# Three of four products of x and the last norm's weights on GpSimd instead of VectorE, behind block one's feed-forward

### What does this kernel compute?

```python
# end of block one
x = x + gt2[:, None, :] * swiglu(modulate(rmsnorm(x, g_ffn[l]), sh2, sc2), w_ffn_in[l], w_ffn_out[l])
...
return rmsnorm(x, g_final)

# start of block two
h = modulate_2(rmsnorm_2(x, ffn1_norm[l]), sh1, sc1)
x = x + FFN_RES_WEIGHT * g1[:, None, :] * swiglu_2(h, ffn1_w_in[l], ffn1_w_out[l])
```

### What was edited?

GpSimd multiplies pieces 0, 1 and 2 by the weights at the head of `twice_norm`, each when that piece of x is there. VectorE multiplies piece 3 and counts it on a semaphore of its own, `xg_last`, and ScalarE and VectorE wait for the two semaphores accordingly. The row of weights is waited for by GpSimd as well.

```diff
             def twice_norm():
 
+                pool.wait_ge(fin_in, 16)
+                for j in range(3):
+                    cs = slice(512 * (j % 2), 512 * (j % 2) + 512)
+                    pool.wait_ge(x_piece, j + 1)
+                    nc.gpsimd.tensor_tensor(yF[j], X[:, j // 2, cs], finrow[0][:, cs], ALU.mult).then_inc(xg_piece, 1)
                 for t in range(TT):
...
                         if f == 0:
-                            act.wait_ge(xg_piece, j + 1)
+                            if j < 3:
+                                act.wait_ge(xg_piece, j + 1)
+                            else:
+                                act.wait_ge(xg_last, 1)
                             run(at(32 + 2 * j, 512), xg[:, t, cs], ACT.Square, scale=float(D) ** -0.5,
...
-                        if f == 0:
-                            dve.wait_ge(x_piece, 4 * f + j + 1)
-                            tt(yF[j], X[:, t, cs], finrow[0][:, cs], ALU.mult).then_inc(xg_piece, 1)
+                        if f == 0 and j == 3:
+                            dve.wait_ge(x_piece, 4)
+                            tt(yF[j], X[:, t, cs], finrow[0][:, cs], ALU.mult).then_inc(xg_last, 1)
 
             def scaled_rows():
 
-                dve.wait_ge(xg_piece, 4)
+                dve.wait_ge(xg_piece, 3)
+                dve.wait_ge(xg_last, 1)
```

More of the change, by code:

```diff
@@ L397, in build @@
         xg_piece = sem("xg_piece")
+        xg_last = sem("xg_last")
         sq_piece = sem("sq_piece")
@@ L1279, in _ @@
                 act.wait_ge(frs_done, 2 + t + 1)
-                act.wait_ge(xg_piece, 4 + t + 1)
+                act.wait_ge(xg_piece, 3 + t + 1)
                 run(XN[:, t, 512:D], xg[:, t, 512:D], scale=rstd[:, 14 + t:15 + t]).then_inc(out_act, 1)
```

### What did one profiled run look like?

How to read it: one execution, slowest core, us unless ns; L and a number is a source line. 1 busy time by engine, 2 the same in 40 slices (tenths; PEclk the granted TensorE clock), 3 DMA queues, 4 the chain that set the end, 5 groups by cost and what they waited for, 6 DMA issues and landing times.

```text
span 1136.4 us, 18424 instructions
## 1 busy us (share of the span) xinstructions
PE 1099.3 (97%) x7660; PEld 991.4 (87%) x7660; DVE 820.3 (72%) x924; ACT 571.8 (50%) x733; POOL 73.0 (6%) x143
## 2 busy tenths in 40 slices
PE   2999999999999999999999999999999999999997
PEld 2899989999999888888788888889999997888885
DVE  1578695886677777777888877888777777655555
ACT  2495453544434554444653544456655546444453
POOL 4000000100000000000300000011000001000001
PEclk8999999999999999999999999999999999999999
DMA  9934556788856587877578788748965654655550
GB/s 282 312 111 146 188 167 199 234 279 259 292 196 209 187 296 244 294 258 256 185 261 297 251 266 276 240 158 252 287 192 184 222 181 132 220 186 186 191 195 37
DMA packets 180258, 250.25 MB, mean 220 GB/s; under 512 B 4859, under 2 KB 147390, under 8 KB 180062
## 3 DMA queue, kind: packets, MB, share of 16 engines
q1 hardware_dynamic: 171550, 216.92, 58.2%
q0 software_dynamic: 8640, 32.38, 8.5%
HBM read 248.23 MB, written 1.05 MB: 219 GB/s over the span
## 4 chain that ended last, share of the span: by engine, by line
PE 86%; DVE 6%; ACT 3%; issue 2%; SPq 2%; DMA 1%; POOL 0%; POOLq 0%; DVEq 0%; ACTq 0%
PE twin L1287 84%; DVE wlo L1911 2%; DVE arena L1919 2%; ACT whi L864 1%; ACT arena L864 1%; DMA arena<-in_w_ada 1%; DVE arena L1911 1%; DVE X L1911 1%; PE twin L1627 1%; SPq L515 1%; SPq L561 0%; DVE arena L1915 0%; ACT A_both L864 0%; PE twin L1747 0%; PE twin L1421 0%
## 5 line engine op out<-in xcount | busy, mean ns | idle before, releaser
L1287 PE MATMUL twin<-A_both,whi 128*128 128x256 f32 (+1 forms) x2208 | 577.8, 339 | 1.5 <-DVE A_both L1911 1.0
L1911 DVE TENSOR_TENSOR wlo<-raw,whi 128x2048 fp32r<-128x2048 f32 (+1 forms) x171 | 386.9, 2264 | 137.7 <-ACT whi L864 137.2
L1287 PE MATMUL twin<-A_both,wlo 128*128 128x256 f32 x1632 | 436.6, 280 | 0.0
L864 ACT ACTIVATE whi<-raw 128x2048 fp32r<-128x2048 f32 x169 | 323.1, 1912 | 175.6 <-PE twin L1287 174.2
L1287 PEld LDWEIGHTS twin<-A_both,whi 128*128 128x128 f32 x2208 | 370.2, 190 | 45.0 <-issue 7.1
L1287 PEld LDWEIGHTS twin<-A_both,wlo 128*128 128x128 f32 x1632 | 309.3, 190 | 11.4 <-DVE A_both L1911 0.6
L1919 DVE SCALAR_TENSOR_TENSOR arena<-ada_raw,arena 128x512 f32<-128x512 f32 x182 | 137.3, 755 | 22.2 <-DMA ada_raw<-in_w_ada 3.9
L864 ACT ACTIVATE arena<-twin 128x512 f32<-128x512 f32 (+5 forms) x171 | 90.8, 556 | 122.5 <-PE twin L1287 91.9
L864 ACT ACTIVATE arena<-arena 128x512 f32<-128x512 f32 (+7 forms) x132 | 69.6, 558 | 159.8 <-DVE arena L1911 126.7
L1287 PE MATMUL twin<-whi,B_hi 128*128 128x512 f32 (+2 forms) x340 | 125.4, 369 | 0.3 <-DVE B_lo L1911 0.3
L1287 PE MATMUL twin<-wlo,B_hi 128*128 128x512 f32 (+2 forms) x340 | 125.1, 368 | 0.0
(11 more groups left out here) (137 smaller groups left out, 861.0 us busy)
## 6 DMA issues: line engine op xcount, KB each, us to landing
raw<-in_w_in SPq DMA_DIRECT2D x48, 1024.0 KB, 6.7
raw<-in_ffn_w_in SPq DMA_DIRECT2D x44, 1024.0 KB, 5.1
ada_raw<-in_w_ada POOLq DMA_DIRECT2D x28, 1024.0 KB, 5.7
ada_raw<-in_w_ada SPq DMA_DIRECT2D x24, 1024.0 KB, 5.1
raw<-in_w_ffn_in SPq DMA_DIRECT2D x22, 1024.0 KB, 5.1
raw<-in_ffn_w_out SPq DMA_DIRECT2D x22, 1024.0 KB, 5.1
raw<-in_w_ffn_out SPq DMA_DIRECT2D x11, 1024.0 KB, 5.5
arena<-in_w_ada SPq DMA_DIRECT2D x8, 1024.0 KB, 12.0
```

Source lines behind the costliest of these rows:

```text
L864: return nc.scalar.activation(o, i, f, **kw)
L1287: return nc.tensor.matmul(o, l, r, start=start, stop=stop, **kw)
L1911: return nc.vector.tensor_tensor(o, x, y, op)
```

### What were the times without the change?

| | |
|---|---|
| median of 3 runs | 1139.32 us (1138.64 to 1139.71) |
| profiled execution | 1138.17 us, span 1136.4 us |
| TensorE busy | 1099.3 us (97%) |
| VectorE busy | 820.3 us (72%) |
| ScalarE busy | 571.8 us (50%) |
| GpSimd busy | 73.0 us (6%) |
| chain that ended last | TensorE 86%, VectorE 6%, ScalarE 3% |

### What did the forecast say?

The bound was a serial stretch between two feed-forwards with TensorE almost idle. GpSimd's third product, then 4.4 us of linked steps and about 1.2 us of VectorE work, bring the root some 1.7 us late: 1141.0 us, range 1139.4 to 1142.9 us.

### Did it help?

New time over old: 1.0032, so close to no change.

The changed kernel takes 1142.81 us (median of 7 runs, 1141.17 to 1143.96), the kernel before in the same job 1138.64 us (median of 7). The ratio is 1.0032, with a 95% interval of 1.0020 to 1.0044: some 4.2 us slower, between 2.3 and 5.0 us.

A forecast was written before the change was run, and what follows sets the result against it.

The forecast's parts named there:

- VectorE's 2.1 us: Between two feed-forwards: three multiplications of 0.69 us leave VectorE, so the last piece of x is ready about 2.1 us earlier.
- The size of the delay to the root: GpSimd's second root, done at 562.53 us before, was to come at 563.1 to 564.5 us, some 1.7 us later.
- The estimate of 1.1 us for one product: Time of one moved multiplication on GpSimd, estimated from a same-width fill (0.5 us) and a half-width strided copy (0.79 us).
- The third product was expected at 557.5 to 558.9 us: End of GpSimd's last moved multiplication: 557.5 us without collisions, 558.9 us if each product shuts out a VectorE add.
- The steps behind it: After GpSimd's third product: twelve linked steps of about 0.27 us, two roots of 0.6 us, and VectorE's adds and scalings between.
- the step of 0.58 us beside VectorE's add: A one-column GpSimd step, said to take 0.19 us otherwise, read as a sign that GpSimd doesn't run freely beside VectorE.
- The step that failed: In the next feed-forward, dense TensorE was to hand nearly all of the root's delay, some 1.7 us, to the end.
- the one way to a time near 1142.5 us: Strongest way to a clear loss: GpSimd's products take 1.5 us each, exclude VectorE throughout, and the root comes 3.2 us late.

### Why was the prediction right in its way and too small in its size?

Times "in" or "into the stretch" are counted from VectorE's first multiplication by the gate row behind block one's feed-forward.

- **The main cause.** The change makes the kernel slower because GpSimd's fourteen linked steps, which turn the sums of squares into roots, queue behind three products of 1.28 us on the same engine, where before they ran between the pieces of x. The first step starts 6.74 us into the stretch instead of 2.27 us, the second root ends at 12.72 instead of 10.23 us, and TensorE's next feed-forward starts 2.5 us later. In most executions, by their mean clocks, TensorE's granted clock then falls in the longer wait, which takes the median loss from about 2.5 us to 4.2 and 4.8 us. With all products left on VectorE, and GpSimd made only to wait for the third, the root came at 12.51 us and the kernel took 2.55 us more than before. With only the first product on GpSimd the root came at 10.45 us, and the time was before's within its interval (+0.61 us, -0.3 to 1.7).
- **That GpSimd becomes the last, and VectorE's 2.1 us are lost** was forecast so and held. x was ready only 0.36 us earlier, since the products shut VectorE's adds out (1.26 to 1.35 us instead of 0.69 us). With the adds reading one operand from PSUM they took 0.69 us beside the products, x came 2.2 us earlier, and the root was still 1.03 us late (the kernel took 0.88 us more than before, -0.2 to 1.8). So of the 2.49 us to the root about 1.5 us came by way of the collisions, which make the third product late, and 1.0 us is left without them.
- **What a collision is worth** depends on the queue behind it: with one product the add took 1.36 us, and the root moved by 0.22 us. The Trainium skill, "SBUF — State Buffer", section "Who interferes with whom", says that the ports which the two engines share are an exclusive lock, that a VectorE instruction with two SBUF inputs contends with a GpSimd instruction that reads SBUF, and that one with at most one SBUF input, outside the two-port modes, doesn't. The runs agree: VectorE's adds begun during a product took 1.26 to 1.67 us with both operands in SBUF, 0.69 us with one in PSUM.
- **The size of the delay to the root** was put at 0.6 to 2.0 us, likeliest 1.7 us, and measured 2.5 us. The estimate of 1.1 us for one product, taken from a fill and a copy, was 0.18 us short. The third product was expected at 557.5 to 558.9 us on the time line of the kernel before and came at 558.96 us, at the far end. The steps behind it, put at 4.4 us plus 1.2 us for waits on VectorE, took 6.06 us, 0.46 us more. The mechanism was right, and both terms were at or over their upper ends. One reading was off without touching the sum: the step of 0.58 us beside VectorE's add takes 0.23 us when it runs free; 0.19 us is the price of another step.
- **The step that failed** is that "TensorE, which is dense from there on, hands nearly all of that to the end". That holds only where TensorE keeps its clock (2.43 of 2.49 us came through in the first profiled execution of the changed kernel). In most executions, by their mean clocks, it hands on more than it gets: its idle time ahead of the first tile's transposes grew from 1.35 to 2.95 us, and in the other profiled execution the granted clock then fell to 0.50 (1.2 GHz) from about 565 to 572 us, which cost another 1.86 us. With ten more small matmuls in that idle time, and nothing else changed, the clock stayed at 1.00 in the profile, and the median loss went from 4.2 and 4.8 us to 2.29 us. The prediction had no term for the clock, and 0.8 us too little on the way to the root. So it said 1141.0 us, and the 1142.81 us measured lie at the upper end of its range (1142.9) and beyond the 0.2% that it held likeliest.
- **That the range held is partly luck.** The forecast was added to 1139.32 us, so its range allowed a loss of 0.1 to 3.6 us; the loss was 4.2 us, and the time came in under 1142.9 us only because the kernel before took 1138.64 us beside it. A second set of executions of the same changed kernel had a median of 1143.88 us. And the one way to a time near 1142.5 us that the prediction named, products of 1.5 us and a root 3.2 us late, is not what happened: the products took 1.28 us and the root came 2.5 us late.
- **How often the clock falls, and what stays open.** Only two executions of the changed kernel were profiled. By the mean granted clock of all twelve, eight had the fall (0.988 to 0.989 or 0.995 to 0.996, 1142.81 to 1144.64 us) and four had not (0.990 to 0.991 or 0.998, 1141.17 to 1142.08 us); for the ten that were not profiled this is inferred. Why it falls in one execution and not in the next of the same program is not shown. A new semaphore alone changes nothing (-0.22 us). The stretch began up to 1.8 us apart in the profiled executions, nearly all of them of different kernels; the kernel before, unprofiled, ranges from 1137.98 to 1140.47 us by itself.

### What carries over to other kernels?

Before work is moved to an idle engine, add up what that engine must do in series from the first input to the last result: here three products of 1.28 us and fourteen linked steps left no slack, although GpSimd was busy for 6% of the span. Where the moved work stands in the engine's program matters as much as its length, and moving the small steps forward helped by only 0.36 us, because the products then came later. A delay ahead of TensorE can cost more than itself if its idle time grows, so look at the granted clock in more than one profile.

### What did the runs show of the hardware?

- A product of two 128x512 fp32 tiles in SBUF takes 1.28 us on GpSimd and 0.69 us on VectorE. The Trainium skill, "GPSIMD Engine Reference", section "3.1 Elementwise — side-by-side cycle accounting", gives a ratio of 1.96 for an add of 2048 columns; here it is 1.28 / 0.69 = 1.86.
- Whichever comes second waits. VectorE's adds with both operands in SBUF, begun during a product, took 1.26 to 1.67 us instead of 0.69 us; a product begun 0.06 us into an add took 1.75 us instead of 1.28 us; and a one-column step of GpSimd took 0.65 us instead of 0.23 us beside VectorE's product (561.18 us), and 0.79 us beside VectorE's scaling, which has one tensor operand (563.67 us).
- An add on VectorE costs the same 0.69 us whether its second operand lies in SBUF or in PSUM, and only the first collides with GpSimd.
- The same program can meet TensorE's clock fall or not: in the changed kernel, after an idle time of 2.95 us, with the same transposes behind it, the granted clock stayed at 1.00 in one execution, and after 2.96 us it fell to 0.50 in another. With GpSimd's wait alone (idle time 2.74 us) it fell from about 564 to 567 us and was back at 1.00 ahead of the wide matmuls, and in that execution the last add to x was 2.47 us late against 2.28 us at the root.
